# The distance mask of an attention, added by a product with the unit matrix in place of an addition on VectorE

## Chip, cores and metric

One core of a Trainium2 chip runs the whole program. The metric is the device time of one execution in microseconds; the median of several runs counts. The profile is of one execution, and its span runs from the first to the last instruction.

## What is computed

The reference is a small network in float32 on 256 positions of width 1024 with a context of 256 more: a block with two kinds of attention, a block with latent attention, each with a feed-forward part, and a block with a recurrent layer and 16 experts. The change concerns the first attention of the first block, eight heads of 64 with two heads of keys and values, a window on the distance and a sink. Cut to what matters:

```python
s_loc = einsum('bnqhgd,bnkhd->bhgnqk', qb, kb) * scale     # queries against 256 positions
s_ctx = einsum('bnqhgd,bchd->bhgnqc', qb, k_ctx) * scale   # and against 256 of the context
valid = (abs(kj - BLOCK - qi) <= WINDOW) & (key_pos >= 0) & (key_pos < n)   # BLOCK = WINDOW = 128
s_loc = where(valid, s_loc, NEG_INF)                        # NEG_INF = -1e30
p_loc, p_ctx, _ = joint_softmax(s_loc, s_ctx, s_sink)
o = p_loc @ v + p_ctx @ v_ctx
```

With 256 positions in two blocks of 128 queries, a query of the first block can be too far only from keys 129 to 255, one of the second only from keys 0 to 126. Half of the 256 masked columns are therefore all zeros.

## The kernel before, in words

The program is written engine by engine: each engine has one list of instructions, and semaphores between them. TensorE writes to eight banks of `ps`, 512 float32 columns each; seven are handed out in turn by `take`, which waits until the bank's last user has freed it. All products go through the helper `mm`, whose instruction is line 401, and transposes through line 885 (attention) and 557 (modulation). SP issues all weight loads (line 2709) into a ring of seven slots, in a fixed order; a load waits until TensorE has used up what its slot held.

The first attention is a list of 32 groups (`ab_groups`): 16 of the differential attention (`"b"`), then 16 of the windowed attention (`"a"`), which is four pairs of heads by four blocks of 128 queries. A group has two score products (`maps`): head a of the pair has its 64 dimensions at partitions 64a to 64a+63 of queries and keys. Blocks 0 and 1 are positions and see all 512 keys, blocks 2 and 3 are context and see 256. Blocks 0 and 1 of the windowed groups have a mask: groups 16, 17, 20, 21, 24, 25, 28 and 29, eight in all.

Class `Attention` interleaves them. TensorE (`pe`) does for each group i: the transposes of its probabilities (`pe_turn`), the value products of group i-1, the scores of group i+3 (`pe_scores`), and then some other work (`pe_ab_beside`): until group 17 dense products of 512 columns of the query and key projections, later products with 32 output columns for the modulation of later layers (`128*32` in the rows). VectorE (`dve`) does the probabilities of group i (lines 974 to 983) and the statistics of group i+2 (`dve_stats`): it waits for a score bank, adds the mask to its first 256 columns (line 921), takes the row maximum (line 922), and after both banks three small steps with the sink (lines 924, 926, 927). ScalarE (`act`) copies the transposed probabilities (line 952) and the output of group i-1 (line 966) and does the exponentials of group i+2 (`act_exp`: line 937 for the sink, line 940 for the scores), which free the score banks.

The mask is 512 columns of the table `FTAB`, 256 for each block of queries; the unit matrix `ident` is another part of that table.

Of the kernel before, what the change touches and what calls it, by code (L numbers as in the profile page):

```python
# [17 lines left out]
ALU = mybir.AluOpType  # L18
# [5 lines left out]
P = 128  # L24
D = 1024
KD = D // P
TX = 256
# [6 lines left out]
WINDOW = 128  # L34
# [115 lines left out]
def build(nc, A, tab_f, tab_m, vrows, out):  # L150
    es = ExitStack()
    with es:
# [26 lines left out]
        ps = es.enter_context(nc.psum_tensor("ps", [P, BANKS, 512], F32))  # L179

        def ft(name, n=None, p=P):
            o, w = FT[name]
            return FTAB[0:p, o:o + (n or w)]
# [4 lines left out]
        ident, ones = ft("ident"), ft("ones")  # L188
# [164 lines left out]
        for i in range(11):  # L353
            c = [512, 1024, 0, 1536, 2048, 2560, 3072, 3584, 4096, 4608, 5120][i]
# [33 lines left out]
        def take(pe, key, fixed=False):  # L388

            b = BANKS - 1 if fixed else sum(n for n in takes[:TURN]) % TURN  # L390
            use = takes[b]
            takes[b] += 1
            place[key] = (b, use + 1)
            if use:
                pe.wait_ge(bank_free[b], use)
            return b

        def mm(out_, lhsT, rhs, start, stop, full=None):


            m = nc.tensor.matmul(out_, lhsT=lhsT, rhs=rhs, start=start, stop=stop)  # L401
            if full is not None:
                m.then_inc(bank_full[full], 1)
            elif owed[0]:
                m.then_inc(weights_used, 1)
                owed[0] -= 1
            return m
# [19 lines left out]
        def full_of(eng, key):  # L427
            b, use = place[key]
            eng.wait_ge(bank_full[b], use)
            return b  # L430
# [38 lines left out]
        V = nc.vector  # L469
# [391 lines left out]
        class Attention:  # L861
# [9 lines left out]
            def pe_scores(self, pe, i):  # L871
                g = self.groups[i]
                if g.ropes:
                    pe.wait_ge(roped.sem, g.ropes)
                banks = [take(pe, ("s", g.key, m)) for m in range(2)]
                for b, (q, k) in zip(banks, g.maps):
                    mm(ps[:, b, 0:g.nk], q, k, True, True, b)

            def pe_turn(self, pe, i):
                g = self.groups[i]  # L880
# [34 lines left out]
            def dve_stats(self, c, i):  # L915
                g = self.groups[i]
                st = ST[:, i % 2, :]
                for m in range(2):
                    b = full_of(c.eng, ("s", g.key, m))
                    if g.mask is not None:  # L920
                        c.step(V.tensor_tensor(ps[:, b, 0:TX], ps[:, b, 0:TX], g.mask, ALU.add))
                    c.step(V.reduce_max(st[:, m:m + 1], ps[:, b, 0:g.nk], axis=AX_X))  # L922
                if g.sink is not None:
                    c.step(V.scalar_tensor_tensor(out=st[:, 0:2], in0=st[:, 0:2], scalar=g.scale, in1=g.sink, op0=ALU.mult,
                                                  op1=ALU.max))
                    c.step(V.tensor_tensor(st[:, 8:10], g.sink, st[:, 0:2], ALU.subtract))
                    ins = V.tensor_scalar(st[:, 2:4], st[:, 0:2], -1.0, None, ALU.mult)
                else:
                    ins = V.tensor_scalar(st[:, 2:4], st[:, 0:2], -g.scale, None, ALU.mult)  # L929
                c.mark(ins, stat_ready, self.stat + i + 1)  # L930
# [373 lines left out]
        def roped_by(*chunks):  # L1304
            return rope_base + 1 + max(ROPED.index(cq) for cq in chunks)
# [132 lines left out]
        for h in range(0, AH, 2):  # L1438
            for qc in range(4):
                k0 = 0 if qc < 2 else TX  # L1440
                maps = [(QK[64 * a:64 * a + 64, h // 2, qc * P:(qc + 1) * P], QK[64 * a:64 * a + 64, 4 + h // 4, k0:T2])
                        for a in range(2)]
                g = h // 4
                vals = [VA[:, t, g * 64:(g + 1) * 64] for t in range(k0 // P, 4)]
                mask = ft("window")[:, qc * TX:(qc + 1) * TX] if qc < 2 else None
                ab_groups.append(Group(("a", h, qc), maps, T2 - k0, DH ** -0.5, [vals, vals], 64,
                                       H[:, h // 2, qc * P:(qc + 1) * P], mask, SINK[:, h:h + 2],
                                       roped_by(4, 5, h // 2), "va"))
# [1376 lines left out]
```

## Time and profile before

| | |
|---|---|
| median of 3 runs | 2424.35 us (2421.68 to 2424.43) |
| the profiled execution, its own time | 2422.87 us |
| its span | 2420.9 us |
| TensorE products busy | 1986.5 us (82%) |
| VectorE busy | 853.4 us (35%) |
| ScalarE busy | 467.8 us (19%) |
| mean granted clock of TensorE | 0.923 |
| windowed part of the first attention | about 195 to 300 us |

Busy time says how long an engine had an instruction in work; it doesn't say who sets the end. For that there is the chain of waits, which is followed back from the last instruction to whatever released it. Starts of TensorE's records are exact, their ends are modelled, so two starts say more than a start and an end. One float32 product shows as two records in each of the rows for products (PE) and weight loads (PEld). `128*64` behind a product is rows by columns of the array that it uses, and `128x512` is the partitions and elements that it streams.

### The profile page before, as it was taken

To read this page: it belongs to the slowest core of one execution; us is meant where nothing else is said; L and a number is where in the kernel's file an instruction comes from. 1 tells how busy PE (TensorE), PEld (TensorE's weight loads), DVE (VectorE), ACT (ScalarE), POOL (GpSimd) and SP (SyncE) were. 2 spreads that over 40 slices of the span, in tenths; PEclk is the share of its full clock that TensorE was granted. 3 is DMA by queue.
4 is the path that set the end of the run, shared out by engine and by line. 5 is a ranking of instruction groups with operands and counts; after the bars stand their busy time and mean duration, and the time that the engine had idled before them with its cause. 6 is when DMAs were issued, how large, how long until landed. Compare 5 with 4: busy or idle time off the path is not lost.

```text
span 2420.9 us, 28426 instructions
## 1 busy us (share of the span) xinstructions
PE 1986.5 (82%) x11571; PEld 1271.4 (53%) x11571; DVE 853.4 (35%) x1697; ACT 467.8 (19%) x1016; POOL 12.6 (1%) x23
## 2 busy tenths in 40 slices
PE   7989899999999999999999997755555565556555
PEld 4454488888548757999877885222111111111112
DVE  3156534555754555788265432100000000000001
ACT  3045542111002455211062222000000000000000
POOL 0000000000000000000000000000000000000000
PEclk9999999999999999999999998988877878877878
DMA  9202922221475621546933345999999999999997
GB/s 379 115 35 101 356 66 70 70 94 59 152 279 150 202 72 52 164 159 215 360 114 139 106 148 202 426 427 427 426 428 428 427 427 427 428 428 427 428 428 329
DMA packets 182177, 615.65 MB, mean 254 GB/s; under 512 B 26208, under 2 KB 122720, under 8 KB 148256
## 3 DMA queue, kind: packets, MB, share of 16 engines
q1 hardware_dynamic: 181264, 611.42, 64.9%
q0 software_dynamic: 784, 2.42, 0.3%
q8 instruction: 92, 1.51, 0.3%
q14 instruction: 37, 0.30, 0.0%
HBM read 612.77 MB, written 1.05 MB: 254 GB/s over the span
## 4 chain that ended last, share of the span: by engine, by line
PE 59%; DMA 36%; DVE 2%; ACT 2%; issue 1%; SPq 0%; POOL 0%; DVEq 0%; ACTq 0%
PE ps L401 58%; DMA ring<-in_expert_w_up 18%; DMA ring<-in_expert_w_down 17%; PE ps L885 1%; DMA ring<-in_ada_w 1%; ACT AR L940 0%; ACT AR L952 0%; PE ps L557 0%; DVE AR L827 0%; DVE X L828 0%; SPq L2709 0%; DVE H L822 0%; DVE ST L922 0%; DVE H L779 0%; ACT AR L1390 0%
## 5 line engine op out<-in xcount | busy, mean ns | idle before, releaser
L401 PE MATMUL ps<-ring,AR 128*32 128x256 f32 (+2 forms) x4336 | 556.9, 611 | 357.7 <-DMA ring<-in_expert_w_up 134.0
L401 PEld LDWEIGHTS ps<-ring,AR 128*32 128x32 f32 (+1 forms) x4336 | 191.2, 132 | 699.4 <-issue 229.3
L401 PE MATMUL ps<-H,ring 128*128 128x256 f32 (+3 forms) x2144 | 488.5, 384 | 2.7 <-ACT H L723 2.0
L401 PEld LDWEIGHTS ps<-H,ring 128*128 128x128 f32 (+1 forms) x2144 | 383.6, 191 | 89.3 <-issue 45.5
L401 PE MATMUL ps<-AR,ring 128*128 128x256 f32 (+2 forms) x1676 | 389.5, 388 | 3.9 <-DVE AR L1087 2.9
L401 PEld LDWEIGHTS ps<-AR,ring 128*128 128x128 f32 x1676 | 295.5, 190 | 88.3 <-issue 54.7
L2564 DVE TENSOR_TENSOR AR<-AR,ps 128x512 f32<-128x512 f32 x16 | 11.0, 687 | 580.8 <-PE ps L401 580.8
L401 PE MATMUL ps<-AR 128*128 128x128 f32 (+7 forms) x1200 | 166.1, 331 | 14.3 <-ACT AR L940 10.1
L401 PEld LDWEIGHTS ps<-AR 128*128 128x128 f32 (+4 forms) x1200 | 123.9, 179 | 44.0 <-issue 41.2
L2581 DVE TENSOR_TENSOR AR<-ps,X 32x256 f32<-32x256 f32 x60 | 25.2, 420 | 254.6 <-PE ps L401 253.1
L2550 ACT ACTIVATE AR<-ps 128x512 f32<-128x512 f32 x16 | 9.6, 597 | 522.2 <-PE ps L401 522.2
L922 DVE TENSOR_REDUCE ST<-ps 128x1 f32<-128x512 f32 (+1 forms) x96 | 57.8, 602 | 65.7 <-PE ps L401 63.8
L401 PE MATMUL ps<-ring,H 128*128 128x512 f32 (+1 forms) x224 | 77.4, 502 | 0.0
L401 PE MATMUL ps<-ring 128*128 128x256 f32 x288 | 68.0, 379 | 0.0
L940 ACT ACTIVATE AR<-ps,ST 128x512 f32<-128x512 f32 (+1 forms) x96 | 59.2, 616 | 23.2 <-DVE ST L929 19.9
L2556 ACT ACTIVATE AR<-ps 128x512 f32<-128x512 f32 x16 | 9.6, 597 | 269.9 <-PE ps L2514 269.8
L401 PEld LDWEIGHTS ps<-ring 128*128 128x128 f32 x288 | 54.7, 190 | 7.4
L401 PEld LDWEIGHTS ps<-ring,H 128*128 128x128 f32 x224 | 37.9, 191 | 36.5 <-issue 36.2
L401 PE MATMUL ps<-H,AR 128*128 128x128 f32 (+2 forms) x312 | 56.2, 331 | 0.0
L589 DVE SCALAR_TENSOR_TENSOR ring<-ring,SC 128x2048 f32<-128x2048 f32 x21 | 49.4, 2352 | 9.6 <-DMA ring<-in_ada_w 9.0
L401 PEld LDWEIGHTS ps<-H,AR 128*128 128x128 f32 (+1 forms) x312 | 47.1, 189 | 4.3 <-issue 0.5
L885 PEld LDWEIGHTS ps<-FTAB,AR 128*128 128x128 f32 x272 | 31.3, 141 | 32.3 <-issue 31.9
(324 smaller groups left out, 1504.8 us busy)
## 6 DMA issues: line engine op xcount, KB each, us to landing
ring<-in_expert_w_gate SPq DMA_DIRECT2D x64, 2048.0 KB, 28.2
ring<-in_expert_w_down SPq DMA_DIRECT2D x63, 2048.0 KB, 28.2
ring<-in_expert_w_up SPq DMA_DIRECT2D x61, 2048.0 KB, 28.2
ring<-in_ada_w SPq DMA_DIRECT2D x36, 2048.0 KB, 7.8
ring<-in_ffn_w SPq DMA_DIRECT2D x44, 1024.0 KB, 7.7
ring<-in_w_in SPq DMA_DIRECT2D x12, 2048.0 KB, 13.9
ring<-in_ffn_w SPq DMA_DIRECT2D x16, 1408.0 KB, 12.1
ring<-in_ab_w_in SPq DMA_DIRECT2D x4, 2048.0 KB, 19.9
```

Source lines behind the costliest of these rows:

```text
L401: m = nc.tensor.matmul(out_, lhsT=lhsT, rhs=rhs, start=start, stop=stop)
L589: ins = V.scalar_tensor_tensor(out=dst, in0=w[:, kk, a:b], scalar=f, in1=dst, op0=ALU.mult, op1=ALU.add)
L885: m = nc.tensor.transpose(ps[:, b, j * P:(j + 1) * P], PR[:, i % 2, u, j * P:(j + 1) * P], ident)
L922: c.step(V.reduce_max(st[:, m:m + 1], ps[:, b, 0:g.nk], axis=AX_X))
L940: c.free(S.activation(PR[:, i % 2, m, 0:g.nk], ps[:, b, 0:g.nk], ACT.Exp, bias=st[:, 2 + m:3 + m], scale=g.scale, accum_out=st[:, 6 + m:7 ...
L2550: c.free(S.activation(GT, ps[:, b, :], ACT.Silu), ("hg", e))
L2556: c.free(S.activation(HT.rearrange("p a b -> p (a b)"), ps[:, b, :], ACT.Copy), ("ht", e))
L2564: c.free(V.tensor_tensor(HS, GT, ps[:, b, :], ALU.mult), ("hu", e))
L2581: ins = V.tensor_tensor(YE[32 * q:32 * q + 32, g, t * TX:(t + 1) * TX], ps[32 * t:32 * t + 32, b, 0:TX], GFR[32 * t:32 * t + 32, t, :], AL ...
```

## The change

In a masked group each score product no longer ends its bank. A second product follows in the same bank: the unit matrix as weights, and as moving operand the 128 columns of the mask that hold anything but zeros. It raises the bank's semaphore. VectorE's addition goes.

```diff
                 for b, (q, k) in zip(banks, g.maps):
-                    mm(ps[:, b, 0:g.nk], q, k, True, True, b)
+                    if g.mask is None:
+                        mm(ps[:, b, 0:g.nk], q, k, True, True, b)
+                    else:
+                        cols, far = g.mask
+                        mm(ps[:, b, 0:g.nk], q, k, True, False)
+                        mm(ps[:, b, cols], ident, far, False, True, b)
...
                     b = full_of(c.eng, ("s", g.key, m))
-                    if g.mask is not None:
-                        c.step(V.tensor_tensor(ps[:, b, 0:TX], ps[:, b, 0:TX], g.mask, ALU.add))
                     c.step(V.reduce_max(st[:, m:m + 1], ps[:, b, 0:g.nk], axis=AX_X))
...
-                mask = ft("window")[:, qc * TX:(qc + 1) * TX] if qc < 2 else None
+                assert WINDOW >= P - 1 and TX == 2 * P
+                far = slice((1 - qc) * P, (2 - qc) * P)
+                mask = (far, ft("window")[:, qc * TX:(qc + 1) * TX][:, far]) if qc < 2 else None
```

The last three arguments of `mm` are: begin a new sum in the bank, end it, and the bank whose semaphore is raised at the end.

## Rows read from the trace of the kernel before

**Rows 1.** The page: busy shares, and the chain that ended last by engine.
```profile
PE 1986.5 (82%) x11571; PEld 1271.4 (53%) x11571; DVE 853.4 (35%) x1697; ACT 467.8 (19%) x1016; POOL 12.6 (1%) x23
PE 59%; DMA 36%; DVE 2%; ACT 2%; issue 1%; SPq 0%; POOL 0%; DVEq 0%; ACTq 0%
```

**Rows 2.** Windows: stretch, length, busy us of each engine, clock, DMA share, GB/s.
```profile
300.00:1526.00 1226.00, 1201.54 (x6155) 966.12 (x6157) 665.12 (x1219) 317.53 (x667) 10.67 (x16) 0.99 0.44 147
```

**Rows 3.** Chain of waits by engine and line, 300 to 1520, then 195 to 300 us.
```profile
by line: PE ps L401 94.0%; PE ps L885 1.2%; issue 0.5%; DVE AR L827 0.3%; DVE X L828 0.3%; DVE H L822 0.3%; DVE H L779 0.2%; PE ps L557 0.2%; PE ps L675 0.2%; PE ps L1958 0.1%; DVE FTAB L2354 0.1%; DVE FTAB L2357 0.1%; POOL H L2740 0.1%; DV
...
by line: PE ps L401 63.9%; PE ps L885 10.3%; ACT AR L940 7.1%; ACT AR L952 7.0%; issue 3.5%; ACT H L966 1.9%; ACT ST L937 1.8%; PE ps L557 1.8%; ACT AR L1393 1.7%; ACT AR L966 0.8%; ACTq L429 0.3%
```

**Rows 4.** Waits of SP's queue, whole span: us in total, times, longest.
```profile
SPq L2709 <- PE ps L401: 2082.4, 257, 66.9
```

**Rows 5.** Who waited for whom, 195 to 300 us: total, times, longest.
```profile
PE ps L401 <- ACT AR L940: 10.1, 8, 2.3
DVE ps L921 <- PE ps L401: 9.5, 8, 3.5
```

**Rows 6.** Line 921: duration ns min/median/max, first and last start, forms.
```profile
L921 DVE TENSOR_TENSOR ps<-ps,FTAB x16: 432/433/433, 203.3 to 276.2; 128x256 f32<-128x256 f32 x16
```

**Rows 7.** Groups by line, 195 to 300 us: busy us, mean ns, idle before.
```profile
L401 PE MATMUL ps<-AR 64*128 64x512 f32 x32 | 9.0, 641 | 0.0
...
L937 ACT ACTIVATE ST<-ST 128x2 f32<-128x2 f32 x16 | 3.3, 203 | 0.5
```

**Rows 8.** Timeline 210.9 to 211.8 us: start, us, engine, line; idle before in brackets.
```profile
211.00 0.17 DVE L927 TENSOR_SCALAR ST<-ST 128x2 f32<-128x2 f32 x1
...
211.49 0.20 ACT L937 ACTIVATE ST<-ST 128x2 f32<-128x2 f32 x1
```

**Rows 9.** Timeline of PE from group 24's scores, 249.2 to 252.8 us, several windows.
```profile
249.23 0.70 PE L401 MATMUL ps<-AR 64*128 64x512 f32 x2
...
249.76 0.60 PE L401 MATMUL ps<-AR 64*128 64x512 f32 x2
...
250.29 1.92 PE L401 MATMUL ps<-ring,SC 128*32 128x512 f32 x16
...
252.14 0.44 PE L885 MATMUL ps<-FTAB,AR 128*128 128x128 f32 x2
...
252.53 0.27 PE L885 MATMUL ps<-FTAB,AR 128*128 128x128 f32 x1
...
252.73 0.33 PE L401 MATMUL ps<-AR 128*64 128x128 f32 x2
```

**Rows 10.** Timelines: scores of the later attention; weight loads (PEld) of group 24.
```profile
881.62 1.98 PE L401 MATMUL ps<-AR,H 96*128 96x512 f32 x4
...
249.23 0.30 PEld L401 LDWEIGHTS ps<-AR 64*128 64x128 f32 x4 [0.17 <-issue]
```

**Rows 11.** Timeline of PE, 181.3 to 182.2 us: 128-column passes of one shape.
```profile
181.34 1.06 PE L401 MATMUL ps<-AR 128*128 128x128 f32 x8
```

**Rows 12.** Timeline of PE: behind group 16's scores; group 21's scores and what follows.
```profile
203.11 2.84 PE L401 MATMUL ps<-H,ring 128*128 128x512 f32 x6
...
230.89 0.70 PE L401 MATMUL ps<-AR 64*128 64x512 f32 x2
...
232.44 0.70 PE L401 MATMUL ps<-AR,FTAB 128*128 128x256 f32 x2 [0.42 <-ACT AR L940]
```

**Rows 13.** A window as in rows 2, then PE's timeline at a lower clock.
```profile
219.50:224.50 5.00, 5.00 (x11) 2.19 (x12) 3.12 (x10) 1.21 (x2) 0.00 (x0) 0.66 0.00 2
...
219.50 1.18 PE L401 MATMUL ps<-AR 64*128 64x256 f32 x4 [2.35 <-ACT AR L940]
220.61 4.01 PE L401 MATMUL ps<-H,ring 128*128 128x512 f32 x6
...
280.61 0.85 PE L401 MATMUL ps<-AR 64*128 64x256 f32 x4 [1.61 <-ACT AR L940]
281.40 3.41 PE L401 MATMUL ps<-ring,SC 128*32 128x512 f32 x16
```

## Prediction

> **What bounds the kernel now.** I read the page's share of busy time and its chain of waits first: TensorE is busy 82% of the span, and the chain that sets the end is TensorE for 59% and DMA for 36% [rows 1]. The DMA part is the tail behind 1526 us. From 300 to 1526 us TensorE is busy 1201.5 of 1226 us at a mean DMA share of 0.44 [rows 2], and the chain cut to 300 to 1520 us holds no DMA piece but 94.0% of L401, the helper that issues every product [rows 3]. SP, which issues the weight loads, waits for TensorE (2082.4 us in 257 waits, [rows 4]): a load starts when a slot of the ring is used up. So what is added to TensorE before 300 us moves all that follows, the tail too, by the same amount; I take it one to one.
>
> The change lies in the second half of the first attention. There (195 to 300 us) the chain is TensorE (L401, L885, L557) and ScalarE (L940, L952, L966, L937), with no VectorE piece in it [rows 3]. The waits say the same: the masking additions waited 9.5 us for TensorE, while TensorE waited 10.1 us for the exponentials of L940 [rows 5]. The first thing to see is that the engine that is relieved is not on the path, and the engine that is loaded is.
>
> **What is removed.** Sixteen additions of 128x256, 433 ns each [rows 6], with some 0.03 us to the next: 16 x 0.46 = 7.4 us of VectorE. I cost this gain at nothing. What hides it: ScalarE comes to a group's exponential (L937 is its first instruction) after copies that wait for TensorE, and finds VectorE's statistics done. L937 has 0.5 us of idle time over 16 instructions [rows 7]. The closest of the masked groups is the second: statistics end at 211.00 + 0.17 = 211.17 us, L937 starts at 211.49 [rows 8]. If this cover were gone, up to 0.92 us a group, 8 x 0.92 = 7.4 us, could be gained: a rival below.
>
> **What is added.** Sixteen products of the unit matrix with 128 columns. An fp32 product is two passes here: the window has 32 records of 64x512 for the 16 masked score products [rows 7]. So 32 passes more, two after each score product. What counts is their place, because the two score products of a group go through the two halves of the array's rows (64x512, heads at partitions 0 to 63 and 64 to 127) side by side: their records start in twos, at 249.23 and at 249.76, and four are over when the next shape starts at 250.29, 1.06 us after the first [rows 9]. A score product without a partner shows what they would be alone: the later attention's four passes of 96 rows take 1.98 us against 1.13 us (0.53 to the second pair and 0.60 for its end) of these four [rows 9, 10]. The loop of the change puts a product of all 128 rows between the two heads. The second head then can't run beside the first; it waits for the mask product.
>
> Nowhere in the trace does a full product stand between two halves, so I build the block from the nearest steps, start to start [rows 9]: first pass to second pass of 512 columns behind a change of shape 0.53 us, second pass to the next shape 0.53; first to second pass of 128 columns and 128 rows behind a change of shape 0.17 (two records end 0.44 after the first start, one lasts 0.27); from the last of these to another shape 0.20 (252.53 to 252.73). Within one shape a 128-column pass costs 0.11 (eight in 1.06, the last 0.27 long: [rows 11]). A masked group becomes head, mask, head, mask: 2 x (0.53 + 0.53 + 0.17 + 0.20) = 2.86 us in place of 1.06, so 1.80 more. Of this 2 x 0.43 is the second head's columns run by themselves, and most of the rest is changes of shape.
>
> What follows each of the eight groups decides how much of it arrives:
> - Groups 16, 17, 20 are followed by dense 128-row products (203.11 us and two more, [rows 12]). The last change of shape falls away (0.11 for 0.20), and the dense run's first gap is 0.43 and not 0.53 (six passes in 2.84 us: 0.53 + 4 x 0.43 + 0.59). Each 1.80 - 0.09 - 0.10 = 1.61.
> - Groups 24 and 28 are followed by the 32-column products of the modulation: 1.80 each.
> - Groups 21, 25, 29 are followed by a product that waited 0.42 us for an exponential [rows 12]; the rows of 25 and 29 repeat those of 21. For 21: 230.89 + 2.86 - 0.09 = 233.66 against a start at 232.44, so 1.22, less 0.06 for its own first gap (0.11 for 0.17): 1.16 each. The exponential it waited for comes behind copies that follow TensorE, so it moves with the earlier additions and hides no more than this.
>
> Sum: 3 x 1.61 + 2 x 1.80 + 3 x 1.16 = **11.9 us**. VectorE is no later than before: the second head's bank is full 1.8 us later, but it has two additions less to do; its statistics end about 4.3 us after the group's first pass (2.62 to the start of the last mask pass, 0.3 to its end, 0.7 and 0.6 for the reduction and the small steps) against 4.2 before, while ScalarE comes 1.2 to 1.8 us later each time. No semaphore wait is added, only the one on a full bank is raised by the mask product; queued behind it on VectorE are the next group's statistics, for which ScalarE waits. POOL's queue isn't touched. SP's weight increments still go with the value products that come before the scores. Weight loads of 195 to 300 us get more time.
>
> Bounds: the price of the added passes lies between 0.11 us a pass with the heads still side by side (below: 2.4 us in all) and the block above.
>
> A rule of the Trainium skill speaks for the block: "TensorEngine Tiling (Array Packing)", Tiling Modes, says that a change of the tiling mode, unlike one of the tile alone, drains TensorE. By it no product of the second head passes the mask product and the 11.9 us stand; that very order no row of this trace shows.
>
> **Rivals.**
> 1. *The second head overtakes the mask product.* The records show that head two's first pass starts before head one's second [rows 9], so something reorders products of one shape. If it does so across a full product: 1.06 + 0.17 + 0.11 + 0.11 + 0.20 = 1.65 for a group; 0.59 behind 24 and 28, 0.40 behind 16, 17, 20, nothing behind 21, 25, 29 (230.89 + 1.56 meets 232.44): 2.4 us, **2426.7 us, no change that can be told**. It decides if at the first masked group head two starts within 0.1 us of head one. Against it: every change of shape in these rows is clean, the old shape's starts all before the new one's. 10%.
> 2. *Weights are loaded ahead across a change of shape.* The first gap behind a change would be that within a shape: 2.86 - 2 x (0.10 + 0.06) = 2.54, and the sum 2 x 1.48 + 3 x 1.29 + 3 x 0.84 = 9.4 us, **2433.7 us**. Against it: the four loads of group 24 start at 249.23 with its first pass, after an idle time of 0.17 us, not before [rows 10]. 6%. The Trainium skill gives such a rule ("TensorE: Matmul & The Clock Gate", Part 3, the mechanism: loads for other row groups or for the background buffer are pulled ahead of running products); this trace shows loads pulled ahead within a shape only.
> 3. *ScalarE did wait for VectorE.* It decides where statistics end after L937 could start; the margin is 0.3 us at the least [rows 8]. Then 7.4 us come back: 11.9 - 7.4 = 4.5, **2428.9 us**; with rival 1 as well it would be 2.4 - 7.4 = -5.0, 2419.3 us, faster. 3%.
> 4. *The clock.* After idle times of 2.35 and 1.61 us TensorE's granted clock fell to the lower level (1.2 of 2.4 GHz) for some 4 us: mean 0.66 in 219.5 to 224.5 us, six dense passes in 4.01 in place of 2.84 us, and sixteen in 3.41 in place of 1.92 us [rows 9, 12, 13]. About 1.6 us each, with the score products before them. Four idle times of 1.61 us fell so once, so with all shifted either may vanish (-3.2) or up to three more arise (+4.8, **2441 us**; 5% for over +3.2).
>
> **How the numbers follow.** The profiled execution took 2422.87 us (span 2420.9); the sum makes it 2434.8. The median of the runs is 2424.35, 1.5 us above: **2436.2 us**. Likeliest case 76%, by itself 2433.0 to 2439.4. The range takes in rival 2 with both low stretches gone (2433.7 - 3.2 = 2430.5) and the runs' own spread (2421.68 to 2424.43): 2430 to 2440, leaving out rivals 1 and 3 and the far end of 4. A measurement tells about 0.2%, 4.8 us. Slower: 76 + 6 + 5 = 87%. Within: rival 1 and a part of 3, 11%. Faster: 2%.
>
> **What would show it.** Right: in a masked group four separate 64x512 starts, the third some 1.4 us after the first; about 32 passes of 128 columns more; VectorE's busy time down by about 6.9 us, and the time unmoved by that; the first product behind 297.6 us about 12 us later, and the tail shifted alike. Wrong: 64x512 records still in twos; ScalarE's exponentials of masked groups earlier against the copies before them; a shift at 300 us that the tail doesn't show.

## The result, and the profile after

The changed kernel took 2437.18 us (median of 5 runs), the kernel before beside it 2424.43 us: 12.8 us more. One of the 5 runs, the one that was profiled, took twice as long (4989.65 us); without it the median is 2436.35 us, 11.9 us more, the ratio 1.0046 [1.003, 1.0062] leaves it out, and the profile shown here is that of a second set of 5 runs (span 2433.0 us, own time 2435.2 us). The second set gave 2437.07 against 2422.92 us, 14.2 us more, a ratio of 1.0048 [1.0036, 1.0061]. Ratios and intervals, here and below, are worked out from the single runs and can differ a little from the quotient of two medians. The prediction's sum for one profiled execution was 2434.8 us.

The page, busy shares and chain by engine:

```profile
PE 2001.6 (82%) x11603; PEld 1278.9 (53%) x11603; DVE 846.4 (35%) x1681; ACT 467.7 (19%) x1016; POOL 12.6 (1%) x23
...
PE 60%; DMA 36%; DVE 2%; ACT 1%; issue 1%; SPq 0%; POOL 0%; DVEq 0%; ACTq 0%
```

Against [rows 1]: 32 more records of products (two for each of the 16 added), 7.0 us less on VectorE in 16 fewer instructions, and TensorE's share of the chain up by a point. VectorE was relieved of what was planned and the time rose.

The chain of waits of 195 to 310 us (lines of the changed kernel: L890, L943, L955, L940 and L969 are L885, L940, L952, L937 and L966 of before):

```profile
by line: PE ps L401 72.3%; PE ps L890 9.8%; ACT AR L955 5.7%; ACT AR L943 4.4%; issue 2.7%; PE ps L557 1.3%; ACT ST L940 1.1%; ACT AR L1396 1.1%; ACT H L969 1.0%; ACT AR L969 0.7%; ACTq L429 0.2%
```

Against [rows 3] the products went from 63.9% to 72.3%, and the exponentials' share fell from 7.1% to 4.4%: part of the time that TensorE waited for ScalarE is now filled with products.

PE's timeline at the masked group that [rows 9] show (start, us, count), from several windows:

```profile
256.58 1.12 PE L401 MATMUL ps<-AR 64*128 64x512 f32 x2
...
257.11 0.59 PE L401 MATMUL ps<-AR 64*128 64x512 f32 x1
257.63 0.49 PE L401 MATMUL ps<-FTAB 128*128 128x128 f32 x2
...
258.05 0.69 PE L401 MATMUL ps<-AR 64*128 64x512 f32 x1
...
258.58 0.59 PE L401 MATMUL ps<-AR 64*128 64x512 f32 x1
...
259.10 0.38 PE L401 MATMUL ps<-FTAB 128*128 128x128 f32 x1
259.31 0.28 PE L401 MATMUL ps<-FTAB 128*128 128x128 f32 x1
...
259.52 0.64 PE L401 MATMUL ps<-ring,SC 128*32 128x512 f32 x4
```

This is the whole result in one place. Before, two records of 64x512 began at 249.23, two at 249.76, and the next shape at 250.29. Now each of the four passes has a start of its own, the third 1.47 us after the first, and the next shape comes at 259.52, 2.94 us after the first pass instead of 1.06.

The same group's weight loads:

```profile
256.58 0.29 PEld L401 LDWEIGHTS ps<-AR 64*128 64x128 f32 x2 [0.17 <-issue]
257.63 0.30 PEld L401 LDWEIGHTS ps<-FTAB 128*128 128x128 f32 x2 [0.76 <-issue]
258.05 0.29 PEld L401 LDWEIGHTS ps<-AR 64*128 64x128 f32 x2
259.10 0.30 PEld L401 LDWEIGHTS ps<-FTAB 128*128 128x128 f32 x2 [0.76 <-issue]
```

Each shape's loads begin with its first pass (256.58, 257.63, 258.05, 259.10 in both views). The loader stood idle for 0.76 us before the mask's weights and didn't use it.

Groups by line and the main waits, 195 to 310 us:

```profile
L401 PE MATMUL ps<-FTAB 128*128 128x128 f32 x32 | 7.8, 326 | 0.0
...
L940 ACT ACTIVATE ST<-ST 128x2 f32<-128x2 f32 x16 | 3.3, 203 | 0.5
...
DVE ST L925 <- PE ps L401: 44.2, 25, 4.3
...
PE ps L401 <- ACT AR L943: 9.7, 7, 2.3
```

ScalarE's first instruction of a group has the same 0.5 us of idle time as before [rows 7]; the maximum on VectorE (L925) now takes the wait for TensorE.

Windows (columns as in [rows 2]): the stretch from the first masked score to the first product behind the attention, and the stretch of [rows 2] itself:

```profile
203.15:309.58 106.43, 96.52 (x643) 47.54 (x643) 52.35 (x171) 54.79 (x149) 0.00 (x0) 0.98 0.65 229
310.00:1537.00 1227.00, 1202.55 (x6148) 967.19 (x6150) 665.06 (x1219) 317.50 (x667) 10.65 (x16) 0.99 0.44 147
```

The first of these in the kernel before:

```profile
202.06:297.63 95.57, 84.38 (x612) 41.02 (x611) 59.25 (x187) 54.79 (x149) 0.00 (x0) 0.96 0.70 249
```

TensorE was busy for 12.1 us more, and the stretch is 10.9 us longer; behind it TensorE is as full as before (1202.6 of 1227 us). PE's timeline in this stretch, at its end and at the later attention:

```profile
223.97 0.81 PE L401 MATMUL ps<-AR 64*128 64x256 f32 x4 [2.35 <-ACT AR L943]
224.71 4.38 PE L401 MATMUL ps<-H,ring 128*128 128x512 f32 x6
...
239.89 0.60 PE L401 MATMUL ps<-AR,FTAB 128*128 128x256 f32 x2
...
294.20 0.70 PE L401 MATMUL ps<-AR 64*128 64x256 f32 x4 [1.61 <-ACT AR L943]
294.83 1.92 PE L401 MATMUL ps<-ring,SC 128*32 128x512 f32 x16
296.69 0.98 PE L890 MATMUL ps<-FTAB,AR 128*128 128x128 f32 x7
...
309.58 0.45 PE L401 MATMUL ps<-H,ring 128*128 128x256 f32 x1 [0.69 <-issue]
...
882.98 0.67 PE L401 MATMUL ps<-AR,H 96*128 96x512 f32 x1 [1.16 <-DVE AR L1772]
```

And in the kernel before, for the last three of these places:

```profile
284.74 0.65 PE L885 MATMUL ps<-FTAB,AR 128*128 128x128 f32 x4
...
297.63 0.45 PE L401 MATMUL ps<-H,ring 128*128 128x256 f32 x1 [0.69 <-issue]
...
871.03 0.67 PE L401 MATMUL ps<-AR,H 96*128 96x512 f32 x1 [1.16 <-DVE AR L1767]
```

The end of the attention moved by 309.58 - 297.63 = 11.95 us, and the later attention, 573 us on, by 882.98 - 871.03 = 11.95 us. Nothing is given back in between. Of the 11.95 us, 1.09 were there before the first masked score (203.15 against 202.06), and 10.86 arose in the stretch.

One correction is needed to compare such stretches. Before, two of TensorE's idle times were followed by some 4 us at the lower clock [rows 13]; here only the first is (224.71: six passes in 4.38 us; the granted clock was 0.66 from 223.97 to 228.93 us). From 294.20 to 296.69 are 2.49 us at a granted clock of 1.00; the same products before, at 0.59, took from 280.61 [rows 13] to 284.74, 4.13 us. So such a piece costs 1.64 us. Without them the stretch took 95.57 - 3.28 = 92.3 us before and 106.43 - 1.64 = 104.8 us after: the change costs 12.5 us there, against a sum of 11.9.

### The profile page after: what moved, and what is told of

Its sections match the earlier page's. It is cut to its first block, busy times and chain, and to the rows that moved or that the text cites. A ratio compares the mean times of both kernels' runs of the same rounds, so it can differ in the third digit from the quotient of the medians.

```text
span 4987.5 us, 28474 instructions
## 1 busy us (share of the span) xinstructions
PE 4916.1 (99%) x11603; PEld 2475.1 (50%) x11603; DVE 846.2 (17%) x1681; ACT 467.7 (9%) x1016; POOL 12.6 (0%) x23
## 4 chain that ended last, share of the span: by engine, by line
PE 98%; DVE 1%; ACT 1%; issue 0%; DMA 0%; POOL 0%; SPq 0%; DVEq 0%; ACTq 0%
PE ps L401 96%; PE ps L890 2%; PE ps L2519 0%; PE ps L675 0%; PE ps L557 0%; ACT AR L2561 0%; DMA AR<-in_ctx 0%; DVE AR L2569 0%; PE ps L1963 0%; PE ps L2421 0%; ACT AR L943 0%; PE ps L2413 0%; ACT H L2596 0%; DVE FTAB L2359 0%; DVE FTAB L2362 0%
## 5 line engine op out<-in xcount | busy, mean ns | idle before, releaser
L401 PE MATMUL ps<-H,ring 128*128 128x256 f32 (+3 forms) x2144 | 1309.2, 839 | 2.7 <-ACT H L723 2.0
L401 PE MATMUL ps<-ring,AR 128*32 128x256 f32 (+2 forms) x4336 | 1081.5, 1108 | 13.0 <-ACT AR L2561 12.1
L401 PE MATMUL ps<-AR,ring 128*128 128x256 f32 (+2 forms) x1676 | 1053.9, 858 | 3.9 <-DVE AR L1090 2.9
L401 PEld LDWEIGHTS ps<-H,ring 128*128 128x128 f32 (+1 forms) x2144 | 753.2, 374 | 514.0 <-issue 512.4
L401 PEld LDWEIGHTS ps<-AR,ring 128*128 128x128 f32 x1676 | 589.7, 379 | 454.6 <-issue 447.2
L401 PEld LDWEIGHTS ps<-ring,AR 128*32 128x32 f32 (+1 forms) x4336 | 317.6, 197 | 737.5 <-issue 716.5
L401 PE MATMUL ps<-AR 128*128 128x128 f32 (+7 forms) x1200 | 412.1, 645 | 11.3 <-ACT AR L943 9.1
L401 PEld LDWEIGHTS ps<-AR 128*128 128x128 f32 (+4 forms) x1200 | 280.8, 348 | 106.2 <-issue 98.4
L401 PE MATMUL ps<-ring,H 128*128 128x512 f32 (+1 forms) x224 | 211.8, 1176 | 0.0
L401 PE MATMUL ps<-ring 128*128 128x256 f32 x288 | 180.4, 836 | 0.0
L925 DVE TENSOR_REDUCE ST<-ps 128x1 f32<-128x512 f32 (+1 forms) x96 | 57.8, 602 | 421.2 <-PE ps L401 420.3
L890 PEld LDWEIGHTS ps<-FTAB,AR 128*128 128x128 f32 x272 | 53.4, 206 | 97.9 <-issue 84.5
L890 PE MATMUL ps<-FTAB,AR 128*128 128x128 f32 x272 | 90.9, 528 | 2.1 <-DVE AR L986 2.1
## 6 DMA issues: line engine op xcount, KB each, us to landing
ring<-in_expert_w_gate SPq DMA_DIRECT2D x64, 2048.0 KB, 10.3
ring<-in_expert_w_down SPq DMA_DIRECT2D x63, 2048.0 KB, 10.6
```

The lines of the kernel that those rows point to most:

```text
L890: m = nc.tensor.transpose(ps[:, b, j * P:(j + 1) * P], PR[:, i % 2, u, j * P:(j + 1) * P], ident)
```

## The experiments

For each kernel the table has the median, that of the kernel before beside it, and the stretch from the first masked score to the first product behind the attention: its length in the profile, how many low-clock stretches fell in it, and the length without these (1.64 us each). The last column is what tells the theories apart; the medians hold low-clock stretches wherever they fall in a run, and differ from it by some microseconds.

| kernel | us | before, us | ratio | stretch, us | low | without |
|---|---|---|---|---|---|---|
| before | | | | 95.57 | 2 | 92.3 |
| e1_again: the changed kernel | 2437.07 | 2422.92 | 1.0048 [1.0036, 1.0061] | 106.43 | 1 | 104.8 |
| e2_mask_last: both masks behind both heads | 2422.61 | 2422.92 | 0.9994 [0.9985, 1.0003] | 94.91 | 0 | 94.9 |
| e3_half_rows: mask on a head's own rows | 2423.09 | 2422.92 | 0.9995 [0.9986, 1.0004] | 95.18 | 1 | 93.5 |
| e4_no_mask | 2424.84 | 2422.92 | 1.0005 [0.9996, 1.0014] | 95.53 | 2 | 92.3 |
| e5_cols256: mask of 256 columns | 2438.87 | 2424.09 | 1.006 [1.0046, 1.0074] | 108.15 | 0 | 108.2 |
| e6_split_all: mask in all 16 groups | 2448.05 | 2424.09 | 1.0098 [1.0084, 1.0112] | 119.99 | 3 | 115.1 |
| e7_out_dve: before, copies on VectorE | 2414.49 | 2424.09 | 0.996 [0.9948, 0.9973] | 89.65 | 0 | 89.7 |
| e8_out_dve_mask_last: e2 and e7 | 2421.74 | 2422.44 | 0.9994 [0.9985, 1.0003] | 94.79 | 1 | 93.2 |
| e9_out_dve_narrow: e7, addition of 128 columns | 2414.37 | 2422.44 | 0.9971 [0.996, 0.9982] | 89.31 | 0 | 89.3 |

Outside the stretch the profiles agree where this can be said: from the end of the first attention to the first scores of the later one they differ by 0.02 us. Ahead of it, in the 74.4 us from the first score of this attention to the first masked one, four of the profiles (e4, e6, e8, e9) are about 3 us longer than others with the same instructions there: the granted clock is 0.50 to 0.57 in two pieces of 4 us, where it was 0.79 and 1.00 in the kernel before. The instructions there are the same, so this is no effect of the edits, and another reason to go by the stretch.

**e1_again** is the changed kernel with no edit.

> The changed kernel once more, for a profile at TensorE's usual clock. My theory: 11.9 us more than before (about 2436 us), and in each masked group the four records of 64x512 start one by one, the third some 1.4 us after the first; the first dense product behind the attention comes about 12 us later than at 297.6 us. Rival (the second head overtakes the mask product): the records still start in twos and the time is 2.4 us above before.

Its rows are those of the result above. The late second head is there, and a second set of runs gives the same ratio.

**e2_mask_last.** The products of the change, in another place: first both heads' scores, then both masks.

```diff
                 for b, (q, k) in zip(banks, g.maps):
-                    if g.mask is None:
-                        mm(ps[:, b, 0:g.nk], q, k, True, True, b)
-                    else:
-                        cols, far = g.mask
-                        mm(ps[:, b, 0:g.nk], q, k, True, False)
-                        mm(ps[:, b, cols], ident, far, False, True, b)
+                    mm(ps[:, b, 0:g.nk], q, k, True, g.mask is None, b if g.mask is None else None)
+                if g.mask is not None:
+                    cols, far = g.mask
+                    for b in banks:
+                        mm(ps[:, b, cols], ident, far, False, True, b)
```

> The same products, but both score products first and both mask products after them. My theory (the cost is the place between the two heads): the heads run side by side again, a masked group takes 1.65 us start to start in place of 1.06, and the kernel is 2.4 us slower than before. Rival (the cost is in the added passes and their loads, wherever they stand): as slow as the changed kernel, 12 us above before.

PE's timeline at the same group:

```profile
250.53 1.13 PE L401 MATMUL ps<-AR 64*128 64x512 f32 x4
...
251.06 0.60 PE L401 MATMUL ps<-AR 64*128 64x512 f32 x2
...
251.59 0.38 PE L401 MATMUL ps<-FTAB 128*128 128x128 f32 x1
...
252.23 0.64 PE L401 MATMUL ps<-ring,SC 128*32 128x512 f32 x4
```

The heads start in twos again, and the block takes 252.23 - 250.53 = 1.70 us. The same 32 passes cost 94.9 - 92.3 = 2.6 us in place of 12.5: four fifths of the change's price is the place of the products, not the products. The median doesn't show the 2.4 us that were expected: it is no different from before. In the profile the two low-clock pieces, 3.3 us, did not fall in this stretch, which more than makes up for the 2.6 us; that the other runs of this kernel avoid them too is not shown.

**e3_half_rows.** Each head's mask uses the rows that the head itself uses, so the array's shape of rows stays. Half of each head's queries go unmasked.

```diff
-                for b, (q, k) in zip(banks, g.maps):
+                for m, (b, (q, k)) in enumerate(zip(banks, g.maps)):
...
                         cols, far = g.mask
+                        r = slice(64 * m, 64 * m + 64)
                         mm(ps[:, b, 0:g.nk], q, k, True, False)
-                        mm(ps[:, b, cols], ident, far, False, True, b)
+                        mm(ps[:, b, cols], ident[r, :], far[r, :], False, True, b)
```

> The order of the changed kernel, but each mask product uses only the 64 rows of its own head (rows 0 to 63 of the unit matrix and the mask for head 0, 64 to 127 for head 1), so that each head masks only half of its 128 queries; the other half goes unmasked. My theory (what stops the second head is the product of all 128 rows): records start in twos, the mask passes too, a masked group takes about 1.28 us, and the kernel is about 1 us slower than before. Rival (two heads run side by side only where their products are neighbours in the list): head after head, some 2.4 us a group, 8 to 10 us above before.

PE's timeline at the same group:

```profile
252.30 1.14 PE L401 MATMUL ps<-AR 64*128 64x512 f32 x4
...
252.83 0.60 PE L401 MATMUL ps<-AR 64*128 64x512 f32 x2
...
253.26 0.40 PE L401 MATMUL ps<-FTAB 64*128 64x128 f32 x4
...
253.58 0.64 PE L401 MATMUL ps<-ring,SC 128*32 128x512 f32 x4
```

Here the list has the order head, mask, head, mask, the order of the change, and yet the second head's passes start with the first's, and all four mask passes come behind them: 1.28 us from 252.30 to 253.58. So not any product between the heads parts them; the one that does uses all 128 rows. Such a product needs both halves and is of another shape as well (128*128 among 64*128), and no run here separates the two: which of them holds the second head back stays open. The stretch cost 93.5 - 92.3 = 1.2 us.

**e4_no_mask.** The kernel before without its additions.

```diff
-                    if g.mask is not None:
-                        c.step(V.tensor_tensor(ps[:, b, 0:TX], ps[:, b, 0:TX], g.mask, ALU.add))
```

> The kernel before without its sixteen additions and with nothing in their place: the mask is left out. My theory (VectorE is covered here): the same time as before, within 1 us. Rival (the exponentials wait for VectorE): up to 7.4 us faster.

The stretch is 95.53 us with both low-clock stretches against 95.57 with both. The 7 us of VectorE are worth nothing here, and the rival in which ScalarE waited for VectorE falls. (The median lies 1.9 us above before, within the noise of the ratio; this profile is one of the four with the lower clock ahead of the stretch.)

**e5_cols256.** The change with all 256 columns of the mask.

```diff
-                mask = (far, ft("window")[:, qc * TX:(qc + 1) * TX][:, far]) if qc < 2 else None
+                mask = (slice(0, TX), ft("window")[:, qc * TX:(qc + 1) * TX]) if qc < 2 else None
```

> The changed kernel with mask products of all 256 masked columns in place of the 128 that hold anything but zeros. My theory (the price has two parts: the place between the heads, which doesn't depend on the columns, and 0.11 us for each pass of 128 columns): four passes longer by 0.11 us in each of eight groups, 3.4 us slower than the changed kernel, some 15 us above before. Rival (the columns are what costs): twice the changed kernel's loss, 24 us above before.

PE's timeline at the same group, first mask and second head:

```profile
256.38 0.48 PE L401 MATMUL ps<-FTAB 128*128 128x256 f32 x1
...
256.70 0.38 PE L401 MATMUL ps<-FTAB 128*128 128x256 f32 x1
257.01 0.69 PE L401 MATMUL ps<-AR 64*128 64x512 f32 x1
```

From the mask's first pass to the second head are 0.63 us, with 128 columns 0.42 (257.63 to 258.05 above). Twice 0.21 us in eight groups are 3.4 us; the stretch grew by 108.2 - 104.8 = 3.4 us. On the path the added columns count one to one. In the medians e5 lies 14.8 us above before and e1 14.2, so there the difference is not seen; low-clock stretches alone can hide that much.

**e6_split_all.** A mask product, of columns that hold zeros, in the other eight groups too.

```diff
-                mask = (far, ft("window")[:, qc * TX:(qc + 1) * TX][:, far]) if qc < 2 else None
+                mask = (far, ft("window")[:, qc * TX:(qc + 1) * TX][:, far]) if qc < 2 else (slice(0, P), ft("window")[:, 0:P])
```

> The changed kernel, and in the other eight windowed groups, which have no mask, a product of the unit matrix with 128 columns of zeros stands between the two heads as well. My theory (the cost is a full product between two heads, wherever): a group of 2 x 256 columns takes 2.1 us start to start in place of 0.63, 1.3 to 1.5 us more in each of eight groups, so 11 us on top of the changed kernel, some 23 us above before. Rival (these groups wait for ScalarE, so their products are covered): less than 4 us on top.

PE's timeline at one of these groups, behind a wait for an exponential:

```profile
245.96 0.67 PE L401 MATMUL ps<-AR 64*128 64x256 f32 x2 [1.61 <-ACT AR L943]
...
246.97 0.48 PE L401 MATMUL ps<-AR 64*128 64x256 f32 x1
...
247.92 0.64 PE L401 MATMUL ps<-AR,FTAB 128*128 128x512 f32 x1
```

The block takes 1.96 us (245.96 to 247.92; 2.1 were expected) where such a group's scores took 0.63 (294.20 to 294.83 of the changed kernel): 1.33 more, in eight groups 10.6 us. The stretch grew by 115.1 - 104.8 = 10.3 us. The wait of 1.61 us ahead of the group is what it was in [rows 13]: a longer block behind a wait isn't paid for by the wait. The change's cost goes with the number of groups whose heads are parted. (The low-clock pieces of this kernel count as three: one, and one about twice as long.)

**e7_out_dve.** The kernel before with the output copies (line 966) given from ScalarE to VectorE (line 989), which is not on the chain, while ScalarE's copies of L966 are (1.9% and 0.8%, [rows 3]).

```diff
-        attn0 = Attention(ab_groups, lambda i, u: AB_TURNED[i % 2][:, u, :, :], pe_ab_beside, act_ab_beside, dve_ab_beside,
-                          act_out=True)
+        attn0 = Attention(ab_groups, lambda i, u: AB_TURNED[i % 2][:, u, :, :], pe_ab_beside, act_ab_beside, dve_ab_beside)
```

> The kernel before, with the output copies of the first attention (L966) done by VectorE in place of ScalarE. Nothing of the change is in it; it tries whether something that lies on the path can be given to the engine that has room. My theory: the copies are 2.7% of the chain of 195 to 300 us, 2.8 us, so up to 3 us faster. Rival (VectorE takes its copies behind two groups' statistics and frees the banks late): as slow as before or slower by 1 to 3 us.

The chain of waits, 195 to 292 us, and its pieces on line 921:

```profile
by line: PE ps L401 64.5%; PE ps L885 11.2%; ACT AR L952 6.4%; ACT AR L940 4.4%; issue 3.7%; DVE ST L922 2.9%; DVE ps L921 1.8%; PE ps L557 1.8%; ACT ST L937 1.1%; ACT AR L1393 0.6%; DVE ST L927 0.4%; DVE ST L924 0.4%; DVE ST L926 0.4%; DVE
...
208.39 0.45 DVE ps L921
...
209.58 0.44 DVE ps L921
```

PE's timeline behind the first wait and behind group 21's scores:

```profile
219.20 0.49 PE L401 MATMUL ps<-AR 64*128 64x256 f32 x2 [2.04 <-ACT AR L940]
...
230.21 0.70 PE L401 MATMUL ps<-AR,FTAB 128*128 128x256 f32 x2
```

This is the kernel that beats both: 9.6 us under before, ratio 0.996 [0.9948, 0.9973]. The copies at L966 are gone from the chain; the wait of 2.35 us [rows 13] is 2.04, and the product behind group 21, which waited 0.42 us [rows 12], waits no more. VectorE now has four additions on the chain, in two groups (0.45 us each). The stretch is 92.3 - 89.7 = 2.6 us shorter, and the part from the first score to the first masked one took 73.15 us in place of 74.40, 1.25 less: four waits there are 0.31 us shorter each, in e8 and e9 as well. These 3.9 us are located, somewhat more than the up to 3 us that were expected. The rest is not: the span of this profile is 7.7 us shorter than before's, of which 3.3 are the two low-clock pieces that it doesn't have and about 2 lie in the tail, whose length differs by up to 3 us between profiles of any of these kernels, while its first score came 1.4 us later. Whether the low-clock pieces and the tail go with the edit, and so why the medians differ by 9.6 us, stays open.

**e8_out_dve_mask_last.** The edits of e2 and e7 together: is the mask as products worth something once VectorE is on the chain?

```diff
-                    mm(ps[:, b, 0:g.nk], q, k, True, True, b)
+                    mm(ps[:, b, 0:g.nk], q, k, True, g.mask is None, b if g.mask is None else None)
+                if g.mask is not None:
+                    cols, far = g.mask
+                    for b in banks:
+                        mm(ps[:, b, cols], ident, far, False, True, b)
...
-        attn0 = Attention(ab_groups, lambda i, u: AB_TURNED[i % 2][:, u, :, :], pe_ab_beside, act_ab_beside, dve_ab_beside,
-                          act_out=True)
+        attn0 = Attention(ab_groups, lambda i, u: AB_TURNED[i % 2][:, u, :, :], pe_ab_beside, act_ab_beside, dve_ab_beside)
```

> The output copies on VectorE as in the run before, and the masks by products behind both heads in place of VectorE's additions. In the run before, the additions of two groups came onto the chain (1.8 us in 195 to 292 us). My theory: that much at most comes back, the products cost TensorE 2.5 us, so it is 1 to 2 us slower than the copies alone, some 8 us faster than before. Rival (with the copies VectorE is what bounds these groups): the 1.8 us and more come back, 10 us or more faster than before. By the trace: from the first masked score to the first product behind the attention 89.7 us with the copies alone; theory 90.5 to 92, rival under 89.7.

The chain of waits, 202 to 296 us, and PE's timeline behind group 21:

```profile
by line: PE ps L401 74.4%; PE ps L889 12.1%; ACT AR L954 5.1%; ACT AR L942 4.0%; issue 1.9%; PE ps L557 1.6%; ACT ST L939 1.1%; ACTq L429 0.2%
```

```profile
234.47 0.71 PE L401 MATMUL ps<-FTAB 128*128 128x128 f32 x4
235.01 0.60 PE L401 MATMUL ps<-AR,FTAB 128*128 128x256 f32 x2
```

VectorE has left the chain, and still the stretch is 93.2 - 89.7 = 3.5 us longer than e7's: more than the 1 to 2 us that were expected. In the kernel before, the product behind groups 21, 25 and 29 waited 0.42 us for an exponential [rows 12], and in e2 the masks fell into that wait for the most part. In e7 it waits no more, so the masks count in all eight groups: at group 21 the product comes 0.54 us after the first mask pass, where without masks it would have come at once. In the medians e8 is 7.3 us above e7's 2414.49, from another set of runs, and no different from before, where 8 us less were expected; of the 7.3, its profile shows 3.5 here, 1.6 for the low-clock piece in the stretch and about 3 ahead of it.

**e9_out_dve_narrow.** e7 with VectorE's addition over the 128 columns that hold anything.

```diff
-                        c.step(V.tensor_tensor(ps[:, b, 0:TX], ps[:, b, 0:TX], g.mask, ALU.add))
+                        cols, far = g.mask
+                        c.step(V.tensor_tensor(ps[:, b, cols], ps[:, b, cols], far, ALU.add))
...
-                mask = ft("window")[:, qc * TX:(qc + 1) * TX] if qc < 2 else None
+                far = slice((1 - qc) * P, (2 - qc) * P)
+                mask = (far, ft("window")[:, qc * TX:(qc + 1) * TX][:, far]) if qc < 2 else None
```

> The output copies on VectorE, and its additions kept, but over the 128 columns of the mask that hold anything but zeros in place of 256. My theory: VectorE's additions take 0.13 us less each, four of them were on the chain, so the stretch from the first masked score to the first product behind the attention is 89.1 to 89.5 us in place of 89.7, and the time can't be told from that of the copies alone. Rival (VectorE bounds most groups): 16 x 0.13 = 2.1 us less.

The chain of waits, 202 to 296 us:

```profile
by line: PE ps L401 69.9%; PE ps L885 11.3%; ACT AR L953 6.8%; ACT AR L941 4.8%; issue 3.1%; PE ps L557 2.0%; ACT ST L938 1.4%; ACT AR L1394 0.6%; ACTq L429 0.3%
```

Halving the addition takes VectorE off the chain, and the stretch is 0.3 us shorter (89.31 against 89.65). The median (2414.37 us) can't be told from e7's.

## Why the prediction was right

The sum was 11.9 us on the path; measured were 12.5 in the stretch that the change touches, and 12.8 and 14.2 in the medians of the two sets.

- **The gain of nothing** held. The 7.0 us that VectorE lost moved nothing: without any mask the stretch is 92.3 us as with the additions (e4), and L937 kept its 0.5 us of idle time.
- **The second head waits for the mask product** held as worked out: four separate starts, the third 1.47 us after the first (1.4 forecast). That the place does it and not the passes is shown by e2 (2.6 us with the same passes); that it takes a product of all 128 rows in this place is shown by e3, with the order of the change and half the rows (1.2 us). Whether the need for both halves or the change of shape is what holds the second head back, the runs don't tell.
- **The block** was forecast at 2.86 us and took 2.94. The term that was mis-sized is the mask product itself, 0.17 + 0.20 = 0.37 us from its first pass to the next shape. It took 0.42 (257.63 to 258.05, 259.10 to 259.52). Twice in eight groups that is 0.8 us; the stretch gave 0.6 over the sum. The 0.17 was read from transposes (L885), whose two weight loads start 0.06 us apart (two records end 0.20 after the first start, one lasts 0.14). The mask's loads start 0.11 apart, and its second pass 0.21 behind the first. So a transpose was too cheap a model for the mask; the loads of the kernel before (first line) and of the changed one (second, the mask's second load alone):

```profile
252.14 0.20 PEld L885 LDWEIGHTS ps<-FTAB,AR 128*128 128x128 f32 x2 [0.84 <-issue]
...
257.74 0.19 PEld L401 LDWEIGHTS ps<-FTAB 128*128 128x128 f32 x1
```

  The 2.62 us to the last mask pass in the prediction's aside on VectorE should be 2.66 by its own steps; nothing hangs on it.
- **The slack** behind groups 21, 25 and 29 was used up as worked out: the product at 239.89 no longer waits, where it had 0.42 us [rows 12]. e8 shows the other side, where this slack is gone.
- **Rival 1**, the second head overtaking, had the sum nearly right for another kernel: 2.4 us was its price, and 2.6 is what e2 takes. On the changed kernel it falls with the starts at 256.58 and 258.05.
- **Rival 2**, weights ahead across a change of shape, falls with the loader's rows: 0.76 us idle, and then the load begins with the pass. The Trainium skill's rule for it ("TensorE: Matmul & The Clock Gate", Part 3) is shown by no run here for two shapes; the Trainium skill's rule on the other side, that a change of the tiling mode drains the engine ("TensorEngine Tiling (Array Packing)", Tiling Modes), agrees with the separate starts at 256.58, 257.63, 258.05 and 259.10, which the need for all rows would give as well.
- **Rival 3** falls with e4. **Rival 4** did occur, one piece fewer than before: 1.6 us less in the profile shown, about offset by the 1.1 us that the changed kernel was late already at the first score of this attention (128.75 us against 127.65), ahead of anything that was changed. That these two nearly cancel is luck. So the own time of 2435.2 us lies closer to the sum's 2434.8 than the parts do.
- **The tail follows one to one** held as far as the later attention: 11.95 us at 309.58, 11.95 at 882.98. The own time grew by 12.3 us.

## What to carry to other kernels

Two products in the two halves of the array's rows shared their time with half-row products between them (e3), and no more with a product on all rows between them; here that took a group's scores from 1.06 to 2.94 us, 0.84 of it the masks, while the same passes behind both cost a fifth as much over the stretch. Before work goes from an idle engine to a full one, find it on the chain of waits: here it was not there, and giving the idle engine more work (e7) was what helped. To compare stretches of some 100 us, count the pieces at the lower clock first.

## What the hardware showed unexpectedly

- **In e3 each half kept its own order.** The list has a head's two passes and its mask's two before the second head, yet the second head's passes begin with the first's (252.30 and 252.83, in twos) and the masks go side by side as well (four in 0.32 us). The records don't name the head; that a pair is one pass of each half is read from the changed kernel, where the two passes of one head start 0.53 us apart (256.58, 257.11). The prediction had seen such starts for neighbours only.
- **After the same idle time the clock was lower in one execution and not in another.** PE's timeline of e2, after the same 2.35 us as in the rows of the changed kernel:

```profile
222.00 0.70 PE L401 MATMUL ps<-AR 64*128 64x256 f32 x4 [2.35 <-ACT AR L942]
222.63 2.84 PE L401 MATMUL ps<-H,ring 128*128 128x512 f32 x6
```

  Six passes take 2.84 us here, 4.38 there; the granted clock was 1.00 here (222.00 to 225.31 us) and 0.66 there. At 1.64 us a piece and up to three in this stretch, the clock moves it by more than e3's whole cost. What decides it was not tried.
